# A new beginning and a reordered forgetting attention in a two-block kernel

### What is the reference?

```python
def first_block(x, ...):
    u = rmsnorm(h, norm_mix[l])
    proj = u @ w_in[l]
    u_ssm, q, k, v = jnp.split(proj, [...], axis=-1)
    y_ssm = s5_branch(u_ssm, ...)
    y_attn = stick_breaking_attention(q, k, v)
...
def fox_mixer(h, w_in, b_f, q_gain, k_gain, w_out):
    proj = h @ w_in
    q, k, v, g, f_logit = jnp.split(proj, [...], axis=-1)
    log_f = log_sigmoid(f_logit + b_f)
    qh = rms_norm(to_heads(q, FOX_HEADS), q_gain)
    kh = rms_norm(to_heads(k, FOX_HEADS), k_gain)
    o = fox_attention(qh, kh, vh, log_f)      # softmax(q.k/sqrt(d) + c[t] - c[s]), causal, c = cumsum(log_f)
    return (o * jax.nn.silu(g)) @ w_out
```

### What was edited?

The beginning: squares go to separate buffers (six chunks of `pp` and the two of `sq`), with two table loads of ScalarE placed by hand; the last square goes to TensorE by itself and the sum of the others follows; matmuls of a zeroed tile, whose result nobody reads, stand ahead of and between these steps; the low half of unit 0 is made in two halves; unit 1 writes banks 7 and 4 in place of 0 and 1; constants and zeroes move to ScalarE, and VectorE forms the S5 maps ahead of q's and k's low halves.

Fox: `add_out(0)` moves between the two instructions of the squares' low half, `store(0)` ahead of the squares' high half, and one more piece of the projection ahead of the sums. ScalarE's last steps of a turn move to the start of the next. In the last pair `U_FOXO + 1` is split later, the last chunk of units `U_FOXO` and `U_FOXO + 1` is copied to `w_last`, and `U_FOXO + 2` is split earlier.

```diff
+        def first_square(c):
+            return pp[:, c, :] if c < DC - 2 else sq[:, c % 2, :]
...
+            def unread(n):
+                for _ in range(n):
+                    nc.tensor.matmul(ps[:, 0, :], M[:, 0, :], M[:, :, :].rearrange("p q c -> p (q c)"), start=True, stop=True)
+
+            def first_sums():
+                pe.wait_ge(sq_done, DC)
+                for t in range(TT):
+                    nc.tensor.matmul(ps[:, SS_BANK[0], t:t + 1], first_square(DC - 1)[:, t * P:(t + 1) * P], ones[:, 0:1],
+                                     start=t == 0, stop=False, skip_group_check=True)
+                pe.wait_ge(acc_done, DC - 1)
...
+            def out_last(b):
+                pe.wait_ge(gated, 16)
+                for half in range(2):
+                    at = slice(P * half, P * half + P)
+                    three(ps[:, 2 * b + half, :], w_last[:, b, 0, at], w_last[:, b, 1, at], uhi[:, DC - 1, :], ulo[:, DC - 1, :],
+                          False, True, block_done)
...
                     scores(1)
-                    out_part(0, range(3, 5))
+                    out_part(0, range(3, 6))
+                    out_part(0, range(6, 7)).then_inc(qk_ss, 1)
                     weigh_values(0)
-                    out_part(0, range(5, 6))
                     transpose_probs(1)
-                    out_part(0, range(6, 7))
                     transpose_rest(1)
...
-                gemm(u3, (U_FOX + 1) % 2, one(0), 256, uhi, ulo, part=range(1, 2))
+                gemm(u3, (U_FOX + 1) % 2, one(0), 256, uhi, ulo, part=range(1, 3))
                 fox_qk_sums(i + 1)
-                gemm(u3, (U_FOX + 1) % 2, one(0), 256, uhi, ulo, part=range(2, DC))
+                gemm(u3, (U_FOX + 1) % 2, one(0), 256, uhi, ulo, part=range(3, DC))
...
+            pe.wait_ge(bias_ready, 1)
+            pe.wait_ge(x_in[1], 16)
+            unread(3)
             pe.wait_ge(first_in, 48)
-            norm_sums(0)
+            first_sums()
+            unread(2)
             norm_spread(0)
-            gemm(0, 0, two(0), 256, uhi, ulo, True, u_wait(0))
+            unread(3)
+            gemm(0, 0, two(0), 256, uhi, ulo, True, u_wait(0), ready=0)
+            gemm(1, 1, [(0, 0, DC, 0, V_BANK0), (P, 0, DC, 0, U_BANK0)], 256, uhi, ulo)
             pe.wait_ge(qk_ready, 2)
-            gemm(1, 1, one(0), 256, uhi, ulo)
-            pe.wait_ge(qk_ready, 4)
-            gemm(1, 1, one(1), 256, uhi, ulo)
             transpose_values(0)
             in_transposes(0)
+            pe.wait_ge(qk_ready, 4)
             u_tokens(0)
...
 # ScalarE, fox
                 if last:
                     act.wait_ge(block_done, DONE[U_FOXO])
                     gated_hi_half(1, range(3))
+                    fox_k_hi(i, 1)
+                    fox_values_hi(i)
                     exps(0)
                     normalise_first()
-                    gated_hi_half(1, range(3, 5))
+                    gated_hi_half(1, range(3, 6))
                     probs_hi(0)
-                    gated_hi_half(1, range(5, 7))
+                    split_static(U_FOXO + 1)
+                    gated_hi_half(1, range(6, 7))
                     exps(1)
+                    act.wait_ge(hi_done, U_FOXO + 2)
+                    for b in range(2):
+                        own.do(copy(w_last[:, b, 0, :], whi[:, (U_FOXO + b) % 2, 256 * (DC - 1):]))
+                    own.sync()
+                    store(0)
+                    act.wait_ge(qk_ss, 2 * FOX_PAIRS + 1)
+                    split_hi(U_FOXO + 2, U_FOXO % 2, (U_FOXO + 2) // 2)
...
+                fox_k_hi(i, 1)
+                fox_values_hi(i)
+                split_hi(None, (U_FOX + 1) % 2, i + (U_FOX + 3) // 2, i * 4 + (DONE[U_FOX] + 4))
                 exps(0)
...
                 exps(1)
+                store(0)
                 fox_squares(i + 1)
-                store(0)
...
 # VectorE
+            def first_norm():
+                for c in range(1, DC - 1):
+                    dve.wait_ge(sq_done, c + 1)
+                    if c >= 2:
+                        dve.wait_ge(acc_done, c - 1)
+                    V.tensor_tensor(acc[:, :], first_square(0) if c == 1 else acc[:, :], first_square(c),
+                                    ALU.add).then_inc(acc_done, 1 if c < DC - 2 else 2)
...
+                own.do(weights_lo(0))
+                dve.wait_ge(bc_done, 1)
+                for c in range(DC):
...
+                    if c == DC // 2 + 1:
+                        weights_lo(1).then_inc(lo_done, 1)
...
-            def fox_squares_lo(i):
-                step(V.tensor_tensor(f_y[:, :, :], qk[:, :, :], qk[:, :, :], ALU.mult))
+            def fox_squares_lo(i, between=None):
+                own.do(V.tensor_tensor(f_y[:, :, :], qk[:, :, :], qk[:, :, :], ALU.mult))
+                if between is not None:
+                    between(0)
+                own.sync()
...
                     normalise_second()
-                    split_lo(i * 2 + (U_FOX + 3), (U_FOX + 1) % 2)
+                    split_static(U_FOXO + 1)
                     add_out(0)
+                    dve.wait_ge(lo_done, U_FOXO + 2)
+                    for b in range(2):
+                        own.do(V.tensor_copy(w_last[:, b, 1, :], wlo[:, (U_FOXO + b) % 2, 256 * (DC - 1):]))
+                    probs_lo(1)
                     gate_arg()
-                    probs_lo(1)
...
-                fox_squares_lo(i + 1)
-                add_out(0)
+                fox_squares_lo(i + 1, add_out)
...
             split_static(1)
...
+            phase(0)
+            in_maps(0)
             q_lo(0)
             k_lo(0)
```

More of the change, by code:

```diff
@@ L267, in build @@
                 sqhi = sb("sqhi", [P, 2, T], F32R, s)
+                w_last = sqhi[:, :, :].rearrange("p b (s c) -> p b s c", s=2)
                 f_t = sb("f_t", [P, 2, T], F32, s)
@@ L299, in build @@
         N_CST = 10
+        V_BANK0, U_BANK0 = 7, 4
         X_PARTS = 4
@@ L375, in build @@
         qk_copy, qk_sq, qk_ss, qk_n, fq_hi, fq_ready = (sem("fox_" + n) for n in (
-            "qk", "squares", "sums", "qk_normed", "qk_hi", "qk_ready"))
+            "qk", "squares", "sums_and_out_part", "qk_normed", "qk_hi", "qk_ready"))
         fvT_ready, g_copy, fv_tr, fv_hi, fv_ready = (sem("fox_" + n) for n in ("vT", "g", "v_transposed", "v_hi", "v_ready"))
@@ L483, in s5_powers @@
                     pool.wait_ge(powers_ready, 2 * k + 2)
+            nc.gpsimd.memset(M[:, :, :], 0.0)
             nc.gpsimd.memset(biases[:, 0:1], EPS)
@@ L520, in three, with gemm @@
                     mm.then_inc(done, 1)
-            def gemm(n, slot, blocks, cols, hi, lo, by_k=False, k_wait=None, part=None, k_then=None):
-                pe.wait_ge(lo_done, n + 1)
+                return mm
+            def gemm(n, slot, blocks, cols, hi, lo, by_k=False, k_wait=None, part=None, k_then=None, ready=1):
+                if ready:
+                    pe.wait_ge(lo_done, n + 1)
                 wh = whi[:, slot, :].rearrange("p (k c) -> p k c", c=cols)
@@ L530, in step @@
                     col, w0, kc, x0, bank = b
-                    three(ps[:, bank, :], wh[:, w0 + k, col:col + P], wl[:, w0 + k, col:col + P],
-                          hi[:, x0 + k, :], lo[:, x0 + k, :], k == 0, k == kc - 1,
-                          block_done if k == kc - 1 else None)
+                    return three(ps[:, bank, :], wh[:, w0 + k, col:col + P], wl[:, w0 + k, col:col + P],
+                                 hi[:, x0 + k, :], lo[:, x0 + k, :], k == 0, k == kc - 1,
+                                 block_done if k == kc - 1 else None)
                 if by_k:
@@ L539, in gemm @@
                         for b in blocks:
-                            step(b, k)
+                            mm = step(b, k)
                         if k_then is not None:
                             k_then(k)
+                    return mm
                 else:
@@ L573, in u_wait @@
                 return lambda k: pe.wait_ge(u_ready, 8 * j + k + 1)
+            def unread(n):
[7 more added lines that the diff above has]
+                pe.wait_ge(acc_done, DC - 1)
+                for t in range(TT):
+                    mm = nc.tensor.matmul(ps[:, SS_BANK[0], t:t + 1], acc[:, t * P:(t + 1) * P], ones[:, 0:1], start=False,
+                                          stop=True, skip_group_check=True)
+                mm.then_inc(ss_done, 1)
             def norm_sums(j):
@@ L955, in out_part @@
             def out_part(b, ks):
-                gemm(U_FOXO + b, (U_FOXO + b) % 2, two(2 * b), 256, uhi, ulo, True,
-                     lambda k: pe.wait_ge(gated, 8 + k + 1), part=ks)
+                return gemm(U_FOXO + b, (U_FOXO + b) % 2, two(2 * b), 256, uhi, ulo, True,
+                            lambda k: pe.wait_ge(gated, 8 + k + 1), part=ks)
+            def out_last(b):
[4 more added lines that the diff above has]
+                          False, True, block_done)
             def fox(i, last=False):
```

(122 more changed lines are left out.)

5 lines of the change are left out of this document (removed).

### What does the profiler show before the change?

The page is one execution under the profiler, slowest core; times in us unless marked ns, Lnnn a source line. Parts: engine busy times, 40 slices in busy tenths (PEclk is TensorE's granted clock), DMA queues, the critical chain, the costliest instruction groups (busy, mean ns, idle before and its releaser), DMA issues.

```text
span 1459.8 us, 18335 instructions
## 1 busy us (share of the span) xinstructions
PE 1384.8 (95%) x6944; PEld 1167.2 (80%) x6944; DVE 964.9 (66%) x1349; ACT 732.6 (50%) x1027; POOL 76.3 (5%) x82
## 2 busy tenths in 40 slices
PE   4899999999999999999989999999999999998997
PEld 3788887888888888888877988877878888887776
DVE  6898885434554444444459777545888899988474
ACT  4577776322432222322346344334568877787352
POOL 3000000000100000000020000011100000000311
PEclk9999999999999999999998999999999999999998
DMA  5111012222223232223221211322222112111211
GB/s 201 59 58 59 2 57 79 95 103 99 87 87 114 89 106 97 86 86 115 87 87 58 87 57 58 104 87 84 96 77 87 58 64 79 57 57 58 101 58 58
DMA packets 19241, 118.22 MB, mean 81 GB/s; under 512 B 2400, under 2 KB 3680, under 8 KB 5616
## 3 DMA queue, kind: packets, MB, share of 16 engines
q1 hardware_dynamic: 18896, 116.38, 22.4%
q0 software_dynamic: 288, 1.05, 0.2%
HBM read 115.32 MB, written 2.10 MB: 80 GB/s over the span
## 4 chain that ended last, share of the span: by engine, by line
PE 68%; DVE 8%; ACT 5%; issue 3%; DVEq 0%; ACTq 0%
PE ps L516 21%; PE ps L518 21%; PE ps L517 21%; DVE wlo L1768 1%; ACT pr L1620 1%; DVE ptlo L2386 1%; ACT whi L1151 1%; DVE st L2216 1%; DVE stlo L2219 1%; ACT sthi L1151 1%; PE ps L592 0%; PE ps L582 0%; PE ps L1012 0%; DVE acc L391 0%; PE ps L1010 0%
## 5 line engine op out<-in xcount | busy, mean ns | idle before, releaser
L516 PE MATMUL ps<-uhi,whi 128*128 128x512 f32 x1104 | 440.8, 399 | 14.4 <-DVE ulo L2253 5.2
L518 PE MATMUL ps<-uhi,wlo 128*128 128x512 f32 x1104 | 433.9, 393 | 0.0
L517 PE MATMUL ps<-ulo,whi 128*128 128x512 f32 x1104 | 433.4, 393 | 0.0
L1768 DVE TENSOR_TENSOR wlo<-wraw,whi 128x2048 fp32r<-128x2048 f32 x105 | 243.3, 2320 | 101.0 <-ACT whi L1151 99.4
L1151 ACT ACTIVATE whi<-wraw 128x2048 fp32r<-128x2048 f32 x105 | 200.3, 1907 | 169.8 <-PE ps L518 169.6
L516 PEld LDWEIGHTS ps<-uhi,whi 128*128 128x128 f32 x1104 | 209.7, 190 | 61.5 <-issue 14.7
L518 PEld LDWEIGHTS ps<-uhi,wlo 128*128 128x128 f32 x1104 | 209.2, 190 | 45.3
L517 PEld LDWEIGHTS ps<-ulo,whi 128*128 128x128 f32 x1104 | 209.8, 190 | 40.9
L516 PE MATMUL ps<-hdhi,whi 128*128 128x512 f32 x256 | 99.6, 389 | 0.0
L517 PE MATMUL ps<-hdlo,whi 128*128 128x512 f32 x256 | 99.6, 389 | 0.0
L518 PE MATMUL ps<-hdhi,wlo 128*128 128x512 f32 x256 | 99.6, 389 | 0.0
(11 more groups left out here) (420 smaller groups left out, 2448.5 us busy)
## 6 DMA issues: line engine op xcount, KB each, us to landing
wraw<-wstream SPq DMA_DIRECT2D x105, 1024.0 KB, 4.7
h<-xT SPq DMA_DIRECT2D x4, 512.0 KB, 5.9
outT<-h SPq DMA_DIRECT2D x8, 256.0 KB, 2.9
s5b<-s5p_d SPq DMA_DIRECT2D x1, 1024.0 KB, 12.2
pe_in<-pT POOLq DMA_DIRECT2D x2, 512.0 KB, 3.8
cst_in<-cst_d SPq DMA_DIRECT2D x5, 64.0 KB, 9.9
reset<-cst_d SPq DMA_DIRECT2D x1, 256.0 KB, 11.0
ones<-cst_d SPq DMA_DIRECT2D x1, 64.0 KB, 2.6
```

What stands on the lines that cost most here:

```text
L516: nc.tensor.matmul(out, lh, rh, start=start, stop=False, skip_group_check=True)
L517: nc.tensor.matmul(out, lh, rl_, start=False, stop=False, skip_group_check=True)
L518: mm = nc.tensor.matmul(out, ll, rh, start=False, stop=stop, skip_group_check=True)
L1768: V.tensor_tensor(wlo[:, slot, :], wraw[:, slot, :], whi[:, slot, :], ALU.subtract).then_inc(lo_done, 1)
```

### How fast was the old version?

| what | value |
|---|---|
| median of 3 runs | 1464.25 us |
| profiled execution, its own time | 1461.63 us |
| its span | 1459.8 us |
| granted TensorE clock, mean | 0.988 |
| TensorE busy | 1384.8 us (95%) |
| VectorE busy | 964.9 us (66%) |
| ScalarE busy | 732.6 us (50%) |
| chain that ended last: TensorE, VectorE, ScalarE, issue | 68%, 8%, 5%, 3% |

### What was predicted before the run?

TensorE, 95% busy, was taken as the bound, so only its idle and slow stretches could be regained: 9 us at the beginning, 5 in the loop, 5 in the last pair, 19 from 1464.25 to 1445 us, range 1437 to 1455.

### What happened to the run time?

Faster: a run takes 1.8% less time than it did.

The changed kernel takes 1437.6 us (median of 4 executions, 1436.39 to 1438.32) against 1464.22 before (4 executions, 1459.1 to 1466.1). The ratio is 0.9821, with a 95% interval of 0.9803 to 0.9839. The forecast was 1445 us, with 1437 to 1455 as its range: 19 us of gain against 26.6.

What follows compares the result with a forecast made beforehand.

Steps and rivals of the forecast that it cites:

- 9 us for the beginning: Beginning of the kernel: terms of 12.9 us were said not to add fully, so 9 us of gain was taken.
- 5 for the attention loop (fox): Attention loop: last transposes wait 0.9 us for the additions in each of seven turns, 6.3 in all; 5 taken.
- 5 for its last pair: Last pair: two waits of 3.1 us removed, against copies and a weight split ahead of the first addition; 5 taken.
- an earlier first projection: Beginning: squares in eight separate places and half the weight's low split moved later start the first projection 5 us earlier.
- the slow start of the first unit: Beginning: first 48 matmuls take 14.0 us against 11.0 in the second unit; unread matmuls should recover most of 3.0.
- a wait between the first two units: Beginning: free banks remove 1.45 us of TensorE idle time.
- one ahead of the transposes of the S5 maps: Beginning: forming the S5 maps ahead of q's low half removes most of the 3.45 us wait before the L615 transposes.
- VectorE's normed chunks would pace the first unit: Beginning: reason given why the 12.9 us of terms don't add fully and only 9 is taken.
- The first wait, for the gated low half: Last pair: splitting U_FOXO+1 later frees ScalarE and removes a wait of 3.1 us.
- The second wait, for the third output unit's low half: Last pair: w_last frees the weight slot early and removes a 3.1 us wait for the weights' low half.
- The new wait for the first addition: Last pair: with copies and a weight split ahead of that addition, transposes may wait about 1 us for it.
- The strongest rival: Loop set by VectorE and ScalarE: delayed squares cost 1 us a turn, beginning pushed back, 1470 us; slower given 0.03.

### Why the prediction came out in its range and 7.4 us too high

The gain comes from idle time and slow matmuls of TensorE that went in three places, which the forecast had named with 9 us for the beginning, 5 for the attention loop (fox) and 5 for its last pair. The traces of before and after put 12.8 us on the beginning and 13.6 on fox, some 6.6 of it in the loop and 7.0 in the last pair, and 2.7 were lost between them in code that is the same: 23.7 in all. The medians differ by 26.6, since the traced execution of before was 2.6 under its median. With fox put back as before, the new beginning alone took 1452.3 us against 1461.45 for the kernel before, measured along with it, and 1437.6 for the whole change: 9.2 for the beginning, 14.7 for fox. So of the 7.6 us by which the gain exceeds the 19 forecast, the medians put 4.7 on fox, 0.2 on the beginning and 2.8 on the kernel before, whose own median was 1464.22 one time and 1461.45 another. The places were right, and most sizes too small. The 1437.6 lie only 0.6 us above the lower end of the range, so that they fell inside is in part luck.

**The beginning: a discount for the wrong reason.** The prediction listed four terms there, 5 for an earlier first projection, 3.0 for the slow start of the first unit (the first 48 projection matmuls), 1.45 for a wait between the first two units and 3.45 for one ahead of the transposes of the S5 maps, 12.9 us in all, and cut them to 9, because VectorE's normed chunks would pace the first unit. That step failed. The transposes came 12.3 us earlier in the trace after the change and 11.2, 11.1 and 10.8 earlier in those of three kernels with the same beginning. The steps lie one behind the other on the same path, and a pace in the first unit touches one of them alone. Nor is it the chunks that hold it. VectorE delivers one every 1.4 us, and TensorE's six matmuls on it, 0.23 us apart, take as long. The unit went from 14.0 us to 12.4 (19.63 to 32.06), and its one wait, 0.82 us at 26.31, comes from the second half of the weight's low half, which the change itself put between two chunks on VectorE:

```profile
23.05 0.68 DVE L1915 TENSOR_TENSOR ulo<-un,uhi 128x512 fp32r<-128x512 f32 x1
23.77 1.23 DVE L1911 TENSOR_TENSOR wlo<-wraw,whi 128x1024 fp32r<-128x1024 f32 x1
...
25.57 0.68 DVE L1915 TENSOR_TENSOR ulo<-un,uhi 128x512 fp32r<-128x512 f32 x1
```

Single terms were off both ways. The 1.45 and the 3.45 went whole. The 5 for the first projection was too much for the squares and the halved split alone: without the unread matmuls it starts at 21.78 against 25.30, 3.5 earlier. In the medians the beginning alone is worth 9.2, next to the 9 forecast; that agreement is luck, as the lead at the transposes was larger in every trace and the four executions spread over 5.2 us.

The reason given for the 3.45, the order of VectorE's work, was incomplete. With the maps formed behind q's and k's low halves again the transposes came 1.5 us later; with unit 2's split put ahead of the maps as well, 5.2. On VectorE the two delay the maps by 3.9 and 3.3 us, and the change leaves 3.1 us to spare ahead of the transposes. So the wait went by both, the order and the work that was taken off ahead of the maps. The zeroes and constants that moved to ScalarE weren't put back, so their share isn't measured.

**The unread matmuls pay at the beginning.** Without them the sums took 1.83 us in place of 0.95 and the spread 2.07 in place of 1.16, the first unit took 13.8 us in place of 12.4, and the first projection started at 21.78 in place of 19.63 to 21.18 in the four traces with this beginning. The maps' transposes came 1.8 to 3.3 us later than in these four. The prediction's bulk of 3.0 is near the upper end, and only 1.4 of it lies in the first unit, where the prediction had put it; the rest lies ahead of the first projection and varies. In the total the kernel without them took 1438.27 us, 0.7 more, which the executions' spread doesn't separate from nothing.

**The loop: the discount wasn't needed.** The mechanism was right. The last transposes of a turn waited 0.9 us for the additions on VectorE. The prediction took 5 of the 6.3 us of seven turns, since VectorE is nearly full in a turn. The product with the first head's values came at 1207.41 and three turns later at 1305.86 before, at 1194.51 and 1290.14 after: 32.82 and 31.88 us a turn, 0.94 over seven turns, or 6.6. The windows of the loop, before and after (us, then busy time of TensorE, of its weight loads, VectorE, ScalarE, GpSimd, then granted clock):

```profile
1093.00:1325.00 232.00, 225.42 (x1216) 192.02 (x1214) 210.97 (x338) 191.13 (x341) 0.00 (x0) 1.00 0.18 63
```
```profile
1083.00:1308.00 225.00, 224.81 (x1214) 192.09 (x1214) 210.47 (x337) 190.17 (x340) 0.00 (x0) 1.00 0.19 65
```

TensorE is busy for 224.81 of 225 us, and VectorE, at 210.47, still has room. The order on VectorE in one turn, before and then after: the addition (`og`) came behind the squares' low half (`sqlo`) and now comes ahead of it.

```profile
1209.81 1.23 DVE L2326 TENSOR_TENSOR sqlo<-f_y,sqhi 128x1024 fp32r<-128x1024 f32 x1
1210.96 0.74 DVE L2393 TENSOR_TENSOR og<-ps,og 64x256 f32 x2
```
```profile
1196.79 0.75 DVE L2487 TENSOR_TENSOR og<-ps,og 64x256 f32 x2
1197.79 1.23 DVE L2420 TENSOR_TENSOR sqlo<-f_y,sqhi 128x1024 fp32r<-128x1024 f32 x1 [0.25 <-ACT sqhi L1619]
```

With the addition put back behind the squares' low half, and all else as changed, the kernel took 1449.75 us, 12.2 more, and each turn 1.9 more. That shows the addition's place as the cause of the loop's gain. The feared loss, squares that come later on ScalarE, didn't reach TensorE. That the longer piece of projection covers it is likely by the order of the program, but no run took that piece back.

**The last pair: one term halved, two missing.** The forecast was 3.1 + 3.1 us for two waits, less about 1 for a new one. The first wait, for the gated low half, lost only half: 1.59 us remain. ScalarE is early now, as forecast, but VectorE is in the middle of a weight split when the gated high half arrives. The timelines of ScalarE and VectorE after the change:

```profile
1306.69 1.67 ACT L1186 ACTIVATE uhi<-og 128x512 fp32r<-128x512 f32 x3 [0.20 <-PE ps L522]
```
```profile
1305.57 2.28 DVE L1825 TENSOR_TENSOR wlo<-wraw,whi 128x2048 fp32r<-128x2048 f32 x1
1307.77 0.67 DVE L2501 TENSOR_TENSOR og<-og,gr  x1
1308.47 0.69 DVE L2412 TENSOR_TENSOR gr<-ps,rms_fox 128x512 f32<-128x512 f32 x1
1309.08 1.28 DVE L2344 TENSOR_TENSOR ulo<-og,uhi 128x512 fp32r<-128x512 f32 x2
```

The second wait, for the third output unit's low half, went whole: 3.12 us. The new wait for the first addition, feared at 1 us, is 0.37. Two terms were missing. A wait of 1.2 us for the exponentials went, covered by more of the output projection. And behind the 3.12 us of idle the trace of before had six matmuls that took 2.69 us (1363.14 to 1365.83) in place of some 1.4, with a granted clock of 0.58 from 1362 to 1366: a further 1.3. Waits and restart give 1.5 + 3.1 + 1.2 + 1.3 - 0.4 = 6.7 against the 5 forecast, and the 1.3 depends on the execution: with the new beginning alone the same 3.12 us of idle was followed by quick matmuls. With only the third unit's split put back late, the kernel took 1440.97 us, 3.4 more. The other terms of this sum are read from the two traces; no run put them back alone.

**What the sum left out.** The change's lead fell from 12.8 to 10.1 us in the first norm after the MLP, whose code is the same. This is one trace against one trace, and in the traces of eight kernels with the same code there the stretch took 65.7 to 68.5 us (last section), so it isn't a price of the change. The strongest rival, a loop bound by VectorE and ScalarE, which would have ended at 1470 us (seven turns at 1 us alone make 1471; how the 1470 is added up isn't said), isn't borne out: in the loop TensorE is idle for 0.19 of 225 us now.

### What carries over to other kernels?

Read each wait of the engine that sets the end together with what ended it, and add up waits that lie one behind the other on one path; discount a term only where the row shows another engine that would be late in its place. When a wait goes away, look at the releaser's own queue (here a weight split of 2.28 us on VectorE ahead of a short step), since that decides whether it goes whole. A small reorder needs all its neighbours: the addition alone moved back cost 1.9 us a turn, twice what it cost before, as the squares' low half then waited 1.01 us for the squares that ScalarE makes behind the moved store. Before an early start in one trace is booked as gain, see how far the same code moves in the traces of other kernels: here the first projection came between 19.63 and 21.18 with the same beginning.

### What did the runs show of the hardware?

**A slow restart isn't certain.** The same 3.12 us of idle in the last pair was followed by matmuls at half clock, 1.2 GHz of 2.4, in the kernel before and in the changed kernel with the third output unit split late (granted clock 0.50 from 1344 to 1346 us), and by none in the kernel with the new beginning alone (1.00). By the rows the two speeds are some 0.43 and 0.23 us from one 128x512 matmul to the next. The page "TensorE: Matmul & The Clock Gate" of the Trainium skill, section "Back-to-back issue gap", gives a gap of about N / 1.2 ns at the lower clock, which makes 427 ns for 512 columns by estimate; the rows agree (0.42, from 1344.21 to 1344.63). The same uncertainty shows at a shorter stop in code that is the same in all kernels: behind 2.1 us of idle, near 950 us, matmuls ran at a granted clock of 0.50 in the traces of before, after and without the unread matmuls, and at 1.00 in the other five.

**Untouched stretches vary by 2.7 us.** From the last MLP matmul on the weights' high half to the first product with a state of the gated linear attention it is 65.8 us in the trace of before, 68.5 after the change, and 65.7 to 67.9 in the six other kernels, which all have this code unchanged. TensorE stands still twice there, for 4.8 to 4.9 and 2.9 us, with a clock of 0.50 between; what differs is when the full clock comes back. The corresponding windows, before and then after:

```profile
770.00:781.00 11.00, 10.25 (x47) 8.41 (x46) 10.75 (x16) 4.61 (x8) 0.00 (x0) 0.90 0.28 95
```
```profile
757.00:768.00 11.00, 10.43 (x39) 8.71 (x39) 10.75 (x15) 4.42 (x7) 0.00 (x0) 0.67 0.28 97
```

In the same 11 us there are 47 matmuls in one and 39 in the other. From there to the first fox scores, again the same code, it is 270.0 us in the three traces with the slow restart near 950 us and 268.4 to 268.5 in the other five. Differences of 1 or 2 us at the beginning can thus drown in a median of four: with the S5 maps formed behind q's and k's low halves the kernel lost 2.9 us by the end of the MLP (747.5 against 744.0, less 0.6 that it started late) and 0.5 in the total. Whether the new beginning makes the later return more likely stays open; one trace of each kernel can't tell.

**The unread matmuls' own time varies.** The first three, six entries of the trace, took 4.21 us in the trace of the change and 4.70 to 5.46 in five other kernels that have them unchanged. The sums behind them started at 11.23 us in the first and at 12.00 to 12.87 in the five, against 11.11 without them, and the first projection moved along, from 19.63 to between 20.25 and 21.18. So the first three can also hold the sums back, by up to 1.8 us. The granted-clock column doesn't help at the beginning: the first unit's matmuls before the change start 0.43 us apart while it reads 1.00, as this window of the kernel before shows:

```profile
27.00:30.00 3.00, 3.00 (x8) 2.32 (x8) 2.93 (x5) 1.26 (x2) 2.69 (x9) 1.00 0.09 36
```

The spacing there, 0.43 us, is the one that goes with 0.50 in the last pair, so at the beginning the spacing has to be read beside the column.
